# Moving the key work inside the convolution's output projection

## What was changed

Before, the keys of tile i and up 2i came ahead of output tile i, and up 2i+1 in its middle. Now a table of product numbers places them: keys 0 and up 0 stay ahead of product 0, and up 2i-1, keys i and up 2i come together ahead of products 8, 14, 21, 27, 34, 40 and 47; up 15 comes ahead of product 50. The splits of the slabs on ScalarE and GpSimd and the gating on VectorE move to other tiles by two more tables.

```diff
-        def pe_tiles(pe, w, name, kt, nt, x, t, ready, freed, rows=P, first=0, slots=4, then=None, ahead=None, mid=None, prior=None):
+        def pe_tiles(pe, w, name, kt, nt, x, t, ready, freed, rows=P, first=0, slots=4, then=None, along=None, prior=None):
             for i in range(nt):
                 j = (first + i) % slots
-                if ahead:
-                    ahead(first + i)
...
                 for k in range(kt):
-                    if mid and k == kt // 2:
-                        mid(first + i)
                     b = i * kt + k
+                    if along:
+                        along(b)
...
+                KEYS_AT = [0, 8, 14, 21, 27, 34, 40, 47]
+                SLAB_AT = {1: 2, 2: 3, 3: 4, 5: 5, 6: 6, 7: 7}
+                GATED_AT = {1: 0, 3: 1, 4: 2, 5: 3, 6: 4, 7: 5}
...
                     def keys(i):
                         if i >= 1:
+                            up(2 * i - 1)
                             pe.wait_ge(kk_made, i)
                         over(KEYS, to_channels(i), root).then_inc(spread, 1)
                         up(2 * i)
+
+                    def along(b):
+                        if b in KEYS_AT:
+                            keys(KEYS_AT.index(b))
+                        elif b == KEYS_AT[7] + 3:
+                            up(15)
...
-                    pe_tiles(pe, w, "conv_out", KD, 8, vx, T2, ya_out, ya_done, slots=2, ahead=keys, mid=lambda i: up(2 * i + 1))
+                    pe_tiles(pe, w, "conv_out", KD, 8, vx, T2, ya_out, ya_done, slots=2, along=along)
...
# ScalarE, after the key scratch of tile i
-                        if i + 2 < 8:
-                            w.act(act, out_slabs[i + 2])
+                        if i in SLAB_AT:
+                            w.act(act, out_slabs[SLAB_AT[i]])
...
# VectorE, after the scan of tile i
-                        if i >= 1:
-                            gated(i - 1)
+                        if i in GATED_AT:
+                            gated(GATED_AT[i])
...
+                    gated(6)
                     gated(7)
...
# GpSimd, after the product of tile i
-                        if i + 2 < 8:
-                            w.pool(pool, out_slabs[i + 2])
+                        if i in SLAB_AT:
+                            w.pool(pool, out_slabs[SLAB_AT[i]])
```

## What the kernel has to compute

```python
def conformer_conv(p, conv_dw, conv_dw_b, conv_ln_g, conv_ln_b, w_conv_out):
    c = p[..., :CONV_WIDTH] * jax.nn.sigmoid(p[..., CONV_WIDTH:])
    c = causal_dwconv(c, conv_dw) + conv_dw_b
    c = jax.nn.silu(layer_norm(c, conv_ln_g, conv_ln_b))
    return c @ w_conv_out                 # 528 x 1024 @ 1024 x 1024
...
    w = -jax.nn.softplus(-(w0 + jnp.tanh(xw) @ w_decay_up)) - 0.5
    a = jax.nn.sigmoid(a0 + xa @ a_up)
    kk = heads(k * k_k)
    kk = kk / jnp.maximum(jnp.sqrt(jnp.sum(kk * kk, axis=-1, keepdims=True)), 1e-12)
    k = k * (1.0 + (a - 1.0) * k_a)
    decay = jnp.exp(-jnp.exp(heads(w)))
```

## Baseline

| | before |
|---|---|
| time, median of 3 | 2308.56 us |
| the profiled execution's own time | 2314.27 us |
| its span | 2312.5 us |
| mean granted clock of TensorE | 0.925 |
| TensorE busy, whole span | 2048.4 us (89%) |
| VectorE busy | 1290.9 us (56%) |
| ScalarE busy | 945.0 us (41%) |
| GpSimd busy | 707.8 us (31%) |

### Profiler output for the unedited kernel

The page is one execution under the profiler, slowest core; times in us unless marked ns, Lnnn a source line. Parts: engine busy times, 40 slices in busy tenths (PEclk is TensorE's granted clock), DMA queues, the critical chain, the costliest instruction groups (busy, mean ns, idle before and its releaser), DMA issues. The chain is left out here.

```text
span 2312.5 us, 37092 instructions
## 1 busy us (share of the span) xinstructions
PE 2048.4 (89%) x14878; PEld 1728.5 (75%) x14878; DVE 1290.9 (56%) x1883; ACT 945.0 (41%) x1476; POOL 707.8 (31%) x352
## 2 busy tenths in 40 slices
PE   6999998789699999688999977688889979999897
PEld 4777835466477777488999766587669969999684
DVE  3446825432588888321899667555441147777402
ACT  4213228723488788442222463234233243332312
POOL 2432300053021212043444245220035515555341
PEclk8998998788799999889999988799789989999899
DMA  4221210022599999223323102221122312222221
GB/s 173 82 73 55 91 55 1 1 73 73 195 349 348 354 350 364 81 82 105 99 92 129 64 29 102 41 37 18 39 87 88 101 37 92 92 92 92 64 92 45
DMA packets 96739, 256.60 MB, mean 111 GB/s; under 512 B 34624, under 2 KB 35904, under 8 KB 95824
## 3 DMA queue, kind: packets, MB, share of 16 engines
q1 hardware_dynamic: 94144, 245.59, 31.4%
q0 software_dynamic: 2448, 8.91, 1.0%
HBM read 235.59 MB, written 18.87 MB: 110 GB/s over the span
## 5 line engine op out<-in xcount | busy, mean ns | idle before, releaser
L1448 DVE TENSOR_TENSOR moe_wlo<-moe_ring,moe_whi 128x1024 fp32r<-128x1024 f32 x198 | 234.3, 1220 | 50.1 <-ACT moe_whi L1444 48.2
L508 PE MATMUL acc<-h_xhi,h_whi 128*128 128x264 f32 x816 | 235.4, 288 | 18.0 <-DVE h_xlo L443 12.2
L508 PE MATMUL acc<-h_xlo,h_whi 128*128 128x264 f32 x816 | 233.9, 287 | 0.0
L508 PE MATMUL acc<-h_xhi,h_wlo 128*128 128x264 f32 x816 | 233.8, 286 | 0.0
L1444 ACT ACTIVATE moe_whi<-moe_ring 128x1024 fp32r<-128x1024 f32 x198 | 205.0, 1058 | 57.9 <-DMA moe_ring<-moe_slabs 38.4
L508 PE MATMUL acc<-ff_xhi,ff_whi 128*128 128x258 f32 x704 | 201.5, 286 | 11.6 <-DVE ff_xlo L443 11.5
L508 PE MATMUL acc<-ff_xlo,ff_whi 128*128 128x258 f32 x704 | 200.4, 285 | 0.0
L508 PE MATMUL acc<-ff_xhi,ff_wlo 128*128 128x258 f32 x704 | 200.4, 285 | 0.0
L382 POOL TENSOR_TENSOR h_wlo<-ring,h_whi 128x1024 fp32r<-128x1024 f32 x51 | 122.4, 2402 | 195.2 <-ACT h_whi L377 195.2
L508 PEld LDWEIGHTS acc<-h_xhi,h_whi 128*128 128x128 f32 x816 | 156.3, 192 | 19.8 <-POOL h_wlo L382 16.3
L1882 DVE SCALAR_TENSOR_TENSOR acc<-cp,par,acc 128x528 f32<-128x528 f32 x232 | 159.1, 765 | 0.0
(11 more groups left out here) (495 smaller groups left out, 5225.3 us busy)
## 6 DMA issues: line engine op xcount, KB each, us to landing
ring<-slabs SPq DMA_DIRECT2D x213, 512.0 KB, 3.5
moe_ring<-moe_slabs SPq DMA_DIRECT2D x198, 512.0 KB, 5.3
tok_rows<-h_tok SPq DMA_DIRECT2D x5, 512.0 KB, 2.9
h_spill<-x2r SPq DMA_DIRECT2D x1, 2112.0 KB, 7.4
v_spill<-rw_v SPq DMA_DIRECT2D x1, 2112.0 KB, 8.7
y_spill<-cp SPq DMA_DIRECT2D x8, 264.0 KB, 4.6
rw_v<-v_spill SPq DMA_DIRECT2D x1, 2112.0 KB, 8.3
x2r<-h_spill SPq DMA_DIRECT2D x1, 2112.0 KB, 8.5
```

Of the source, the lines that this page charges most:

```text
L508: mm = nc.tensor.matmul(acc[j][0:rows, s, 0:t1 - t0], wp[:, at:at + rows], xp[:, t0:t1], start=(k == 0 and m == 0), stop=(k == kt - 1 and ...
L1448: tensor_tensor(wlo[u % AHEAD][:, :], ringm[u % AHEAD][:, :], whi[u % AHEAD][:, :].bitcast(F32), ALU.subtract).then_inc(w_lo[u % 2], 1)
```

## A guess before measuring

No single engine was taken as full: a loop across four sets the stage's pace. Gains of 4.7 us less 1.7 in the tail make 3 us, less 1 us for late slabs and clock: 2306.5 us, range 2299 to 2314.

## On the chip

New time over old: 1.0059, so slower.

The changed kernel took 2328.13 us, the median of 20 runs (2315.41 to 2332.0), against 2312.6 us for the kernel before in the same series (20 runs, 2304.72 to 2319.11). The ratio is 1.0059, 95% interval 1.0048 to 1.0071: it is slower by 0.6%.

What follows compares the result with a forecast made beforehand.

Steps and rivals of the forecast that it cites:

- a microsecond taken off for doubt: Whole stage: 1 us taken off the 3 us gain for late slab splits and clock drops while keys wait for kk.
- The start: First tile: its eight products run while ScalarE's operands appear, so keys of tile 1 start near 1347.5, 4.3 us earlier.
- The loop: Odd tile's keys to the next odd tile's: 1.4 us more, about 1.5 us less, staying near 21.2 us, three times over.
- The clock: TensorE: keys waiting 3 to 4 us for kk let the clock drop; shares 1 us with the late slabs.
- the two more products: From an odd tile's keys to the next second projection: six products instead of four, 1.4 us more.
- the part from the second projection to the next kk: In the loop: ScalarE no longer waits for a tile's end before slab and exponentials, about 1.5 us less.
- The late slabs: Slabs are split late, slab 5 only beside the product needing it; shares 1 us with the clock.
- The tail: Last second projection to last gating, 12.15 us before: a slab copy and one more gating add 1.7 us.
- The rival: Loop: slab waits and half-clock products, some 3 us in each of three rounds, giving 2315 us; chance of slower 0.03.

## Looking back

### Why the prediction was wrong

The prediction was 2306.5 us, at most 2314: 3 us gained in the sum, 2 after a microsecond taken off for doubt, against 2308.56. Measured were 2328.13 us against 2312.6, so 15.5 us lost. The base had been 4 us low, which doesn't change this.

**The cause.** The new tables put work of the other engines too late for TensorE: it stood 8.17 us at product 32 for the gating of projected tile 2, of which 5.55 us lengthened the stage, it waited for slabs, and part of the products ran at the lower clock (6.3 us in two rounds); two more products in each round took 4.4 us, and the tail behind up 15 grew by 4.9 us. Against that stood 5.3 us won at the start. In the trace the stage grew by 14.9 us, from 105.0 to 119.9. What shows it is the kernel in which three placings are mended together (tile 2 gated before the decays, the second projections four products behind their keys, four slabs split one tile earlier): its stage took 101.5 us (2.1 us less than it would be with a slab split at tile 1, as the kernel before has it), and the whole kernel 0.9983 of the time before (0.9966 to 1.0000) where the change took 1.0059 (1.0048 to 1.0071).

How the loss divides among the three is less sure. With one of them mended the stage took 114.5 us (gating), 116.6 (projections) and 114.4 (slabs), some 3.1 us of each fall being a difference between executions. By whole-kernel times they are worth 0.0016, 0.0002 and 0.0021, each with an interval that overlaps that of the changed kernel, and 0.0076 together. The traces show one reason why they are worth little alone: with the slabs mended, the wait for the gating of tile 2 grew from 8.17 to 9.70 us.

**The start, right.** That the keys of tile 1 would come 4.3 us earlier was near: it was 5.33 us, with a wait of 0.21 us in place of 5.54.

**The loop, wrong.** This is the step that failed: that a round would stay near 21.2 us three times over. The rounds (from the keys of one odd tile to those of the next) took 24.99, 31.34 and 21.87 us, 13.6 us more than before together. Of these, 5.55 us are a wait for an accumulator and 6.3 us the lower clock in two rounds, of which the first was left out and the second was put at less than 1 us; the other 1.8 us are what two more products in each round cost over what was saved behind them. So up 15 came 10.0 us later in the stage, where 4.7 us earlier was forecast.

- The two output accumulators. I followed keys, projections, exponentials and decays round the loop, but not the wait of output tile 4 for the gating of tile 2, which the new table puts behind two decays. TensorE stood 8.17 us ahead of product 32, and the keys of tile 5 came 7.15 us after their kk, not 1.60. That is 5.55 us of the 14.9.
- The clock. I took 1 us off for it and for the late slabs together. From an odd tile's keys to its second projection I counted 1.4 us more than before for two more products; the first two rounds needed 4.6 us more each, 3.1 of them because the products ran at the lower level. In the first round they are not shown to be the change's, as none of the six other kernels with the new start had them. Filling TensorE's waits with unused matmuls, with tile 2 gated early, kept the clock at 1.00 and took the stage from 114.5 to 106.3 us. In the traces, then, the clock was worth 8.2 us in that kernel; the times of the two kernels (1.0043 and 1.0024) agree in direction only, as their intervals overlap.

The other terms of the loop were nearer: the two more products took 1.5 us at the upper clock, where 1.4 were counted, and the part from the second projection to the next kk became 0.9 us shorter in each round (15.2 to 14.3), where 1.5 us were counted.

**The late slabs, named but undersized.** TensorE waited 2.17 us at product 16, 3.51 at product 40 and 1.17 at product 48. I had them inside the single microsecond of doubt. The first two stood where the keys would have waited for their kk anyway (they still started 0.81 us after it), so they show in the rounds only through the clock; the third lies in the 1.7 us by which the way from the keys of tile 7 to up 15 grew.

**The tail, mis-sized.** It was to grow by 1.7 us, from the slab copy and one more gating; it grew by 4.9 us, from 15.67 to 20.54. The copy (1.04 us) and the second gating (0.61) were there. Beside them, up 15 ran at the lower clock (2.13 us instead of 1.15), the decays took 8.70 us instead of 7.40 beside GpSimd's split of slab 7, and from the last gating to the recurrence it took 1.05 us more. That last term stays open: four of the other kernels also gate two tiles at the end, and there it took 2.85 to 3.00 us, against 2.82 before and 3.87 here. With the slabs split one tile earlier the tail took 16.85 us.

**The rival, right in kind.** The strongest way to the other side was slab waits and half-clock products inside the loop, some 3 us in each of three rounds, and 2315 us. Both were there (3.1 us of lower clock in each of the first two rounds); the accumulator wait was not in it, and slower by over 0.5% had a chance of only 0.03. Its 2315 us lay outside the range of 2299 to 2314 beside which it stood: the range was built around the sum and not around what an unchecked wait can do.

**What stays open.** The slow stretches need not fall in the same place in each execution: the kernel with tile 2 gated early ran the first round in 21.91 us where the changed kernel's trace shows 24.99, though the code is the same up to the end of that stretch. So single traces of one kernel may differ by some 3 us, and the split of the 14.9 us between the terms is that of one execution, which at 2330.95 us was 2.8 us over the median. What the first tile is worth with everything else as before wasn't isolated: a kernel built for it took 0.9997 of the time before (0.9972 to 1.0022), but it also put the keys behind an accumulator's wait, which cost it 4.5 us in its trace.

### What to carry to other kernels

When a table moves work between tiles, write down for each engine every wait that it then meets, the freeing of the accumulators as well as the data: the longest wait here, 8.17 us, was for a buffer that the new table gives back later. Here a loop over several engines set the pace and TensorE had slack in it, so that with fewer products in a round it waited instead, and behind waits of 3.7 to 3.9 us for kk its clock was 0.56 to 0.61, just where the loop needs the products. Undo the parts together as well as one by one: alone, each of three edits looked worth 0 to 5 us in time, inside the noise, and together they were worth 17.6 us (0.0076 of 2312), clear of it. And look at the part of a trace that comes ahead of the edit: what differs there is what two executions of one kernel differ by.

### What the runs showed of the hardware

With matmuls of no use in its waits, TensorE's granted clock was 1.00 in two stretches where it was 0.81 and 0.59 without them, and the stage got shorter though TensorE had more to do. In the changed kernel the clock also fell to 0.50 at 1387.5 us, in the middle of a stretch in which TensorE had been busy since 1373.7, and back to 1.00 at 1390.9; nothing in the rows just before it explains that. A VectorE multiplication of 128x528 elements with both inputs in SBUF took 1.89 us where it overlapped a GpSimd split of a slab, and 0.71 us where GpSimd had no work at its start.
